# A weight block moved forward in the stream, and filler products on TensorE in two places, in an eight-core encoder layer

**Profiler page.** The page is one execution under the profiler, slowest core; times in us unless marked ns, Lnnn a source line. Parts: engine busy times, 40 slices in busy tenths (PEclk is TensorE's granted clock), DMA queues, the critical chain, the costliest instruction groups (busy, mean ns, idle before and its releaser), DMA issues.

```text
span 425.8 us, 6520 instructions; the slowest of 8 cores (405.7 to 425.8 us)
## 1 busy us (share of the span) xinstructions
PE 389.5 (91%) x2060; PEld 302.1 (71%) x2060; DVE 285.6 (67%) x538; ACT 194.0 (46%) x303; POOL 12.6 (3%) x32
## 2 busy tenths in 40 slices
PE   3735999999999999999889999999899999999993
PEld 1413977768677877876479999844578888788872
DVE  2455875797677796681667697653437688859873
ACT  5223753343434234312775303571446555666751
POOL 2000000000000000000007020000000000000000
PEclk9999999999999999999958888888788888888999
DMA  7999999999999999999993479067999999998001
GB/s 206 329 343 346 334 342 344 303 294 340 340 339 335 338 343 343 333 328 339 336 325 129 194 232 334 29 227 268 272 326 353 340 353 338 355 348 272 6 0 49
DMA packets 17026, 120.35 MB, mean 283 GB/s; under 512 B 1889, under 2 KB 2017, under 8 KB 2530
## 3 DMA queue, kind: packets, MB, share of 16 engines
q1 hardware_dynamic: 16994, 119.95, 84.1%
HBM read 119.42 MB, written 0.52 MB: 282 GB/s over the span
## 4 chain that ended last, share of the span: by engine, by line
PE 86%; DMA 4%; DVE 4%; ACT 2%; issue 2%; SPq 1%; DVEq 0%; ACTq 0%
PE pgu L1339 16%; PE pgu L1511 10%; PE py L1392 9%; PE pgu L1337 7%; PE pgu L1467 5%; PE pgu L1468 5%; PE pgu L1472 5%; PE ph L1404 5%; PE py L1542 4%; DMA raw<-ada 4%; PE py L1369 2%; PE py L1370 2%; PE py L1371 2%; PE ph L1530 2%; PE ph L1268 1%
## 5 line engine op out<-in xcount | busy, mean ns | idle before, releaser
L767 DVE TENSOR_TENSOR w_lo<-raw,w_hi 128x2048 fp32r<-128x2048 f32 x53 | 120.3, 2285 | 17.4 <-ACT w_hi L461 17.2
L1339 PE MATMUL pgu<-h,w_hi 128*128 128x384 f32 x352 | 112.1, 384 | 8.1 <-DVE w_lo L773 8.1
L461 ACT ACTIVATE w_hi<-raw 128x2048 fp32r<-128x2048 f32 (+1 forms) x57 | 104.0, 1847 | 1.7 <-DMA raw<-gu 1.4
L1337 PE MATMUL pgu<-h,w_lo 128*128 128x192 f32 x308 | 79.0, 256 | 0.7 <-DVE h L902 0.7
L1339 PEld LDWEIGHTS pgu<-h,w_hi 128*128 128x128 f32 x352 | 65.4, 191 | 12.7 <-issue 12.7
L1337 PEld LDWEIGHTS pgu<-h,w_lo 128*128 128x128 f32 x308 | 59.4, 193 | 1.0 <-issue 1.0
L782 DVE SCALAR_TENSOR_TENSOR raw<-raw,silu_c 128x1024 f32<-128x1024 f32 x40 | 48.5, 1220 | 16.2 <-DMA raw<-ada 16.1
L1511 PE MATMUL pgu<-work,raw 128*128 128x192 f32 (+1 forms) x224 | 40.9, 355 | 1.7 <-ACT work L540 1.7
L1392 PE MATMUL py<-raw,hf_buf 128*128 128x512 f32 x88 | 42.3, 605 | 0.0
L1511 PEld LDWEIGHTS pgu<-work,raw 128*128 128x128 f32 x224 | 40.5, 224 | 1.9 <-issue 1.9
L1467 PE MATMUL pgu<-w_hi,h 128*128 128x512 f32 x88 | 38.6, 439 | 0.0
(11 more groups left out here) (216 smaller groups left out, 483.7 us busy)
## 6 DMA issues: line engine op xcount, KB each, us to landing
raw<-ada SPq DMA_DIRECT2D x36, 1024.0 KB, 13.7
raw<-gu SPq DMA_DIRECT2D x22, 1024.0 KB, 14.1
raw<-dn SPq DMA_DIRECT2D x22, 1024.0 KB, 14.2
raw<-g SPq DMA_DIRECT2D x22, 1024.0 KB, 10.8
raw<-w_in SPq DMA_DIRECT2D x7, 1024.0 KB, 11.5
raw<-w_out SPq DMA_DIRECT2D x4, 1024.0 KB, 10.2
x_own_sb<-x_own SPq DMA_DIRECT2D x1, 512.0 KB, 4.5
y<-x_own_sb SPq DMA_DIRECT2D x2, 256.0 KB, 2.5
```

The lines of the kernel that those rows point to most:

```text
L461: act_fn(split_of(b)[0][:, first:end], src[:, first:end], ACT.Copy).then_inc(hi_r, 1)
L767: TTo(lo, raw_at(b)[0], hi.bitcast(F32), ALU.subtract).then_inc(lo_r, 1)
L1337: mm(to, wlo[:, w], h_hi, start=False, stop=False)
L1339: last = mm(at, whi[:, w], h_k, start=k == 0, stop=k == KT - 1)
```

**Starting point.**

| what | value |
| --- | --- |
| time, median of 2 runs | 429.01 us |
| the profiled execution: its time, its span on the slowest core | 427.63 us, 425.8 us |
| spans of the eight cores | 425.4, 425.6, 425.5, 425.8, 424.8, 425.4, 405.7, 406.5 us |
| PE busy, its weight loads | 389.5 us (91%), 302.1 us (71%) |
| VectorE, ScalarE, GpSimd busy | 285.6, 194.0, 12.6 us |
| DMA | 120.35 MB, mean 283 GB/s |

**Reference program.**

```python
mod = (jax.nn.silu(c) @ ada_w[l] + ada_b[l]).reshape(B, 3 * N_SUB, 1, D_MODEL)
...
    shift, scale, gate = mod[:, 3 * i], mod[:, 3 * i + 1], mod[:, 3 * i + 2]
    h = rms_norm(x, norm_pre[l, i]) * (1.0 + scale) + shift
    return x + RES_WEIGHTS[i] * gate * rms_norm(fn(h), norm_post[l, i])
...
x = sublayer(x, 0, lambda h: swiglu(h, ffn1_w_gate[l], ffn1_w_up[l], ffn1_w_down[l]))
x = sublayer(x, 1, lambda h: token_mixer(h, mix_w_in[l], ...))
x = sublayer(x, 2, lambda h: swiglu(h, ffn2_w_gate[l], ffn2_w_up[l], ffn2_w_down[l]))
```

**Patch.** Three things change.

1. In STREAM, block gu 0 moves from seventh to third place; blocks ada 1, 5, 2 and 6 move one place back; ada 7, ada 3 and gu 1 stay where they were.
2. Unit 0 is computed chunk by chunk, gate and up of a chunk together, each as its input comes. ScalarE and VectorE split block gu 0 ahead of chunk 0, and VectorE takes the scale blocks one by one. The number that modulation's users wait for (mods_at) follows.
3. Products whose result nobody reads are added on PE: warm_up (128x128, 3, 8 and 9 of them) between the parts of unit 0, and keep_busy (128x256, 3, 1 and 4) around the steps of the mixer's norm. They write columns or banks of PSUM that are free there; two waits (gb_r, gh_r) that own_transposes has are also set ahead of the first.

```diff
-STREAM = [ADA0[n] for n in (0, 4, 1, 5, 2, 6)] + [("gu", 0), ADA0[7], ADA0[3], ("gu", 1)]
+STREAM = [ADA0[0], ADA0[4], ("gu", 0)] + [ADA0[n] for n in (1, 5, 2, 6, 7, 3)] + [("gu", 1)]
...
-            return {1: (3, 4, 6, 8)[j // 2], 2: 9, 3: 10, 4: 11, 5: 14, 6: 15, 7: 16, 8: 17}[m]
+            return {1: 2 * (j // 2) + 2, 2: 9, 3: 10, 4: 11, 5: 14, 6: 15, 7: 16, 8: 17}[m]
...
             pre_norm(0)
-            for n in range(2):
-                first_copy(n)
+            first_copy(0)
+            for half in range(2):
+                split_hi(HALVED[0], half * D, (half + 1) * D)
             h_hi(0, 0)
+            first_copy(1)
             first_copy(2)
             h_hi(0, 1)
             h_hi(0, 2)
-            for half in range(2):
-                split_hi(HALVED[0], half * D, (half + 1) * D)
             first_copy(3)
...
-            adas(ADA0[4:6])
-            for jj in range(2):
-                modulation(1, 2 * jj, 2 * jj + 2)
-            for jj in range(2):
-                modulation(0, 2 * jj, 2 * jj + 2)
+            adas(ADA0[4:5])
+            modulation(1, 0, 2)
+            modulation(0, 0, 2)
+            for half in range(2):
+                split_lo_half(HALVED[0], half)
             h_lo(0, 0)
+            adas(ADA0[5:6])
+            modulation(1, 2, 4)
+            modulation(0, 2, 4)
             h_lo(0, 1)
             adas(ADA0[6:7])
             modulation(1, 4, 6)
             modulation(0, 4, 6)
             h_lo(0, 2)
-            for half in range(2):
-                split_lo_half(HALVED[0], half)
             adas(ADA0[7:8])
...
+            def keep_busy(dst, count):
+
+                for _ in range(count):
+                    mm(dst[:, 0:2 * P], ident[:, :], dist[:, :, :].rearrange("p c k -> p (c k)"), start=True, stop=True)
...
+            def warm_up(count):
+
+                for _ in range(count):
+                    mm(bank(0)[:, 384:512], ident[:, :], ident[:, :], start=False, stop=False)
...
             group_cols(0, range(0, 4))
+            pe.wait_ge(gb_r, 1)
+            pe.wait_ge(gh_r, 1)
+            keep_busy(bank(0), 3)
             halo_total(2)
+            keep_busy(bank(0), 1)
             own_transposes()
             pe.wait_ge(grp_r, 2)
             group_cols(0, range(4, 8)).then_inc(col_mm, 1)
             halo_transposes()
+            keep_busy(bank(3), 4)
```

More of the change, by code:

```diff
@@ L1313, in start @@
                 transposes(0)
+                first_cols(0)
                 first_rows(1)
-                first_cols(0)
                 first_cols(1)
+                for n in range(2):
+                    first_unit(n, 0)
                 first_rows(2)
                 first_cols(2)
-                first_unit(0, 0, 1, 2)
+                warm_up(3)
+                for n in range(2):
+                    first_unit(n, 1)
+                warm_up(8)
+                first_unit(0, 2)
                 first_rows(3)
+                first_unit(1, 2)
                 first_cols(3)
-                first_unit(1, 0, 1, 2)
-                first_unit(0, 3)
-                first_unit(1, 3)
+                warm_up(9)
+                for n in range(2):
+                    first_unit(n, 3)
             def project(dst, s, whi, wlo, tiles=range(KT), own=False):
```

**Outcome.** Faster: a run takes 1.0% less time than it did.

The changed kernel takes 424.54 us (median of 11 runs, ten of them at 423.24 to 426.35 and one at 450.17) beside 428.81 us of the kernel before (10 runs, 428.00 to 429.42). The ratio is 0.9896, 95% interval 0.9876 to 0.9917: 4.3 to 4.5 us less, where 5.3 were forecast (423.7). That is inside the range; the gain is clear of the noise, but only 1%.

What follows compares the result with a forecast made beforehand. The first FFN was held bound by PE, with DMA at full share beside it; PE's work before 46 us and at 206 to 222 us was on the path. 429.0 less 2.8 (start) and 2.5 (norm) gave 423.7 us, range 420.0 to 429.0.

Steps and rivals of the forecast that it cites:

- The norm: At the mixer's norm: fillers start the mixer 1.6 us sooner and save 1.75 us of cold products; 2.5 us taken.
- The thin place: At the norm, 212.8 to 215.6 us, only transposes and one-column products: the clock may fall, leaving 1.6 us gain.
- The start: In unit 0: reordered stream, chunk-wise work and fillers bring chunk 3 forward by 1.5 to 3.2 us; 2.8 taken.
- the warm end: In unit 0's TensorE chain: at full clock the scale columns are done at 39.9 us, cold at 41.6.
- by about 37 us: Sign of a right forecast at the start: TensorE's clock is at full by about 37 us.
- Nothing takes these gains back later: After start and norm: weights arrive ahead, as SyncE waits 124.0 us for freed slots, so no gain is lost.
- the two g2 blocks: Before the mixer's first gate: they come no sooner, but PE needs that gate some 10 us after the first product.
- The limiter: In the mixer: the 0.81 clock stays where it is in the program, starting some 5 us after the first products.
- A: Start and norm: only one of the two gains pays, about 426.4 us; chance 0.17.
- B: Start and norm: the fillers run cold and delay what follows, 432.2 us; chance 0.08.
- C: First FFN: earlier density brings the 0.81 limit there, 18 us more, about 442 us; chance 0.03.
- D: Mixer: the limiter stays away without a step from half to full clock, about 403.6 us; chance 0.10.

Runs made afterwards that it cites:

- e1: Changed kernel without the eight keep_busy fillers at the mixer's norm (new start only); 415.92 us, ratio 1.0025 to the kernel before.
- e2: Kernel before plus only the eight keep_busy fillers at the norm (old start); 411.87 us, ratio 0.9958 to the kernel before.
- e3: Changed kernel without the 20 warm_up fillers in unit 0; 412.41 us, ratio 0.9987 to the kernel before.
- f0: Kernel before, unchanged, rerun on chip 1 for its trace; 411.76 us, ratio 0.9981 to other runs of the kernel before.
- f1: Changed kernel, unaltered, rerun on chip 1; 410.39 us, ratio 0.9936 to the kernel before.
- e4: Changed kernel with VectorE's modulation reductions in the first FFN set behind the unit's output; 411.21 us, ratio 0.9929 to the kernel before.
- f2: Changed kernel fetching only the first half of modulation blocks VectorE reads in the first FFN (result partly wrong); 406.43 us, ratio 0.9848 to the kernel before.
- g4: Changed kernel keeping only the last four of the norm's fillers; 408.90 us, ratio 0.9899 to the kernel before.
- g1: Changed kernel with first-FFN down blocks swapped ahead of the modulation block directly before them; 407.84 us, ratio 0.9902 to the kernel before.
- g2: g1 plus VectorE's reductions behind the unit's output and ScalarE's chunk 1 ahead of the copy of row 2; 406.72 us, ratio 0.9891 to the kernel before.
- g3: Changed kernel without the last four of the norm's fillers; 409.48 us, ratio 0.9921 to the kernel before.

**Why the prediction came near, and which step failed.**

- **The norm, 2.5 taken of 1.6 to 3.3:** right in mechanism, and in its range. From slowest to slowest core the mixer starts 1.8 us sooner behind the FFN (1.6 forecast), and the cold products behind it give 1.5 (1.75 forecast): 3.3 together, 3.2 between e1 and e2. On the mean of cores 0 to 5, which were limited before and after, it is 1.0 and 1.3, since three of them had the mixer at 11.8 us already. The thin place from 212.8 to 215.6 us, for which 0.8 was taken off, did not lower the clock on any core of the changed kernel, nor of the other kernels that had both groups of fillers.
- **The start, 2.8:** unit 1 came 2.2 us sooner on the mean, and 1.0 from slowest to slowest core. The term was too large on core 6: its block 2 was read at 28.88 us (27.1 forecast), and the 1.8 us stayed in the chain, with VectorE's last columns at 42.17 (39.9 forecast) and chunk 3 at 44.64 (42.4 to 44.1). The spread over cores is the cause: the block landed at 28.64 us on core 6 and at 27.09 to 27.54 on the others, and core 3 has the same row product at 27.33. That the clock is the gain, not only what lets one take the warm end, was named but weighed too low: e3 shows that without it nothing is left. At full clock "by about 37 us" held roughly: to stay there until the mixer, a core came to it at 29.8 to 38.7 us, before the change at 40.3 to 42.6.
- **The step that failed: "Nothing takes these gains back later. The queue of weights is ahead."** The first FFN became 0.9 us longer on the mean and 1.8 on the slowest core, and 2.1 longer on chip 1. The step rested on SyncE's waits for freed slots (124.0 us; now 133.6) and on one block, the last of gate 1. Those waits show that slots were full when asked for, not that the next block read was there. What the runs showed in its place: the blocks landed when they had landed before, though PE was 2 us ahead (the ninth down block at 171.9 us before and 171.8 after, 174.5 in f0 and 174.3 in f1), so a sooner start eats into the time between a block's landing and its use. The down blocks are where it ran out (f1, e4): PE idles for 0.5 us instead of 0.0 on the first chip and for 2.1 instead of 0.5 from f0 to f1, and with fewer bytes in the stream it does not (f2). The DMA share of 1.00 beside a PE that is always busy was a reason to look for this.
- **The same step, its clause on the two g2 blocks ahead of the mixer's first gate:** "when the full DMA queue brings them, not sooner" was right, but not that this is harmless because PE needs that gate only at its fifth tile. VectorE's convolution stands behind their low halves. At full clock 1.2 us are lost behind the convolution's first product (f0 to f1), and 1.4 us of waiting for VectorE's result stand there. On the first chip, where PE is at 0.81 from 223 us on, it does not show: limited cores took 58.88 us from the convolution to the second FFN before and after.
- **The limiter kept where it is in the program:** it held as a price, and roughly as a place. The 0.81 on core 6 began 5.3 us after the mixer's first product (5 forecast), on cores 0 to 5 4.1 to 4.9 us after it and on core 7 7.8. Before, it was 8.1 us on core 3, of which 3.5 were at half clock. It lasted 161.9 us on core 6, and 162.3 on core 3 before. But all eight cores were limited instead of six (of the die with cores 4 to 7, cores 4 and 5 alone before). That costs the slowest core nothing. The Trainium skill ("TensorE: Matmul & The Clock Gate", Part 1) has a whole die fall to 13/16 soon after a third core on it runs dense matmuls; here eight cores ran the first FFN densely at 1.00 for 159 us, so the trace again disagrees as to when, and before the change cores 6 and 7 stayed at 1.00 beside cores 4 and 5 at 0.81.
- **The rivals:** A (one gain only) did not happen as put, though on chip 1 the first FFN takes back 2.1 of the start's 2.4 us. B showed itself only in g4. C and D did not occur: no 0.81 before 219.5 us, and on the first chip no core without it. On chips 1, 3 and 5 the mixer ran without it, but in the kernel before too, so this is no effect of the change.

Why the sum was near: on the mean of cores 0 to 5 the start gave 2.3 us (2.8 forecast), the first FFN took 0.8 back (nothing forecast), the norm gave 2.3 (2.5 forecast), and 0.3 came behind the second FFN's start. Together that is 4.1, beside the 4.3 of the medians. So the two gains were read rightly to half a microsecond, and the step that failed cost little here. That it did was luck: the forecast had no term for it, and on chip 1 the same step costs 2.1 us in the first FFN and 1.2 behind the convolution's first product, and 2.0 of 5.4 us are left by the second FFN. From slowest to slowest core of the two single executions the terms are 1.0 for the start, 1.8 back in the FFN, 3.3 for the norm and 0.5 behind it, 3.0 in all; there a start's gain that was much too small met a norm's gain above the 2.5 taken.

A version that beats both kernels is not shown. g1 and g2 have the lowest ratios beside g4 (0.9902, 0.9891 and 0.9899; f1 has 0.9936), but they ran on another chip than f1, all these intervals overlap, and g1 reaches the second FFN later than g3 and g4 do. An order that brings the down blocks sooner without holding back the mixer's, such as the exchange without its last place, was not tried.

**What to carry to other kernels.**

Cheap products that nobody reads, put exactly into the waits of a tuned TensorE kernel, can pay by the clock alone (some 3 us here at each of two places), but only where the engine comes to them warm or has time to spare; and a gain in one stage need not reach the end. Before crediting a gain ahead of a loop at a DMA share of 1.00, list for each kind of block when it lands and when it is read: a full queue and waits for freed slots don't mean that the next block is there. Follow a gain to the next transfer whose time is set by the stream, here the g2 blocks, as what stands behind that transfer will not move. When a block changes places, ask also which later block waits for its slot (g1). And compare an experiment with a run of the same chip: against f1 the exchange of g1 seemed to give 2.7 us in the first FFN, against g3 and g4 0.2 to 0.7.

**What was not expected of the hardware.**

- **The 0.81 level differed between the chips.** On the first chip every core of the changed kernel shows this in the mixer (core 4, 224 to 299 us):

```profile
224.00:299.00 75.00, 72.50 (x409) 58.17 (x407) 51.28 (x162) 33.29 (x82) 4.53 (x7) 0.80 0.69 215
```

  On chip 1 the same kernel (f1, core 7) shows:

```profile
230.00:299.00 69.00, 65.07 (x469) 50.06 (x471) 51.36 (x166) 34.07 (x88) 2.37 (x3) 1.00 0.78 258
```

  The kernel before takes 428.81 us on the one and 413.74 on the other. In several runs on chips 3 and 5 the 0.81 came only at 354 to 360 us, on some cores (e1: cores 4 to 7).
- **Clock and fillers differ by core.** The same program at the start came to full clock for good between 29.8 and 38.7 us, and in g3 the clock fell on four cores of eight.
- **A mixer at full clock waits for another engine than one at 0.81.** The changed kernel reaches the convolution 3.8 us sooner on the first chip (cores 0 to 5) and keeps all of it up to the second FFN, and PE waits 0.0 us for VectorE's convolution. On chip 1 it comes 3.3 us sooner, waits 1.4 us there, and keeps 2.0.
- **The rate of the stream differs by 1% between executions, and PE's idle time goes with it.** With the same order of blocks f1 has 335 GB/s, the ninth down block at 174.3 us and 2.1 us of idle time in the first FFN; g3 and g4 have 338 and 339 GB/s, that block at 171.5 and 171.0 us, and 0.5 and 0.1 us.
